# The slots of a weight ring, each lengthened by 16 bytes

### Which function is being tuned?

```python
def swiglu(x, w_gate, w_up, w_down):
    return (jax.nn.silu(x @ w_gate) * (x @ w_up)) @ w_down

def first_block(...):            # two layers: sparse attention, then a gated linear recurrence
    h = x
    for layer in range(2):
        mix = dsa_mixer(h, ...) if layer == 0 else hgrn2_mixer(h, ...)
        h = layer_norm(DEEPNORM_ALPHA * h + mix, ...)
        h = layer_norm(DEEPNORM_ALPHA * h + swiglu(h, ...), ...)
    return h

def second_block(x, ...):        # one layer: gated linear attention beside latent attention
    h = rms_norm_2(x, pre_mix_norm)
    proj = h @ w_in
    ...
    gates = jax.nn.sigmoid(h @ w_gate + b_gate)
    g_a, g_b = jnp.split(gates, 2, axis=-1)
    x = x + rms_norm_2((g_a * y_a + g_b * y_b) @ w_out, post_mix_norm)
    h = rms_norm_2(x, pre_ffn_norm)
    return x + rms_norm_2((jax.nn.silu(h @ w_ffn_gate) * (h @ w_ffn_up)) @ w_ffn_down, post_ffn_norm)

def reference(...):
    return second_block(first_block(x, ...), ...)
```

### Which lines change?

Each row of the ring gets four elements more than a tile fills, so that slot n begins 8208 n bytes behind slot 0 instead of 8192 n: at 0, 16, 32, 48, 0 and 16 bytes within 64. The instructions use the first 2048 elements of a row, as before. Behind `wh` and behind `wl` a gap of 32 bytes makes each ring's growth 128 bytes. The scratch of dynamic DMA is set to 8192 bytes.

```diff
 RING = 6
 TW = 2048
+ROW = TW + 4
...
-        wh = sb("wh", [P, RING, TW], F32R)
-        with nc.sbuf_tensor("stage", [P, RING, TW], F32) as stage:
-            pass
-        wl = sb("wl", [P, RING, TW], F32R)
+        wh = sb("wh", [P, RING, ROW], F32R)[:, :, 0:TW]
+        sb("gap_wh", [P, 8])
+        with nc.sbuf_tensor("stage", [P, RING, ROW], F32) as stage_rows:
+            stage = stage_rows[:, :, 0:TW]
+        wl = sb("wl", [P, RING, ROW], F32R)[:, :, 0:TW]
+        sb("gap_wl", [P, 8])
...
-    nc = bacc.Bacc("TRN2", target_bir_lowering=False, num_devices=1)
+    nc = bacc.Bacc("TRN2", target_bir_lowering=False, num_devices=1, dynamic_dma_scratch_size=8192)
```

### What does the profiler show before the change?

How to read it: one execution, slowest core, us unless ns; L and a number is a source line. 1 busy time by engine, 2 the same in 40 slices (tenths; PEclk the granted TensorE clock), 3 DMA queues, 4 the chain that set the end, 5 groups by cost and what they waited for, 6 DMA issues and landing times.

```text
span 1100.5 us, 15631 instructions
## 1 busy us (share of the span) xinstructions
PE 1074.5 (98%) x6604; PEld 939.6 (85%) x6604; DVE 403.0 (37%) x730; ACT 554.4 (50%) x741; POOL 775.8 (70%) x201
## 2 busy tenths in 40 slices
PE   8989999999999998999999999999999999999997
PEld 7867888888889997888888899999999988888886
DVE  5984311118743677511110051821184333111103
ACT  6583453443257876444434256465566356443520
POOL 5623698788578751888888868776675767988880
PEclk9999999999999998999999999999999999999999
DMA  9211665555455431575555446544452555555541
GB/s 364 89 39 43 238 222 187 191 191 183 146 208 191 155 116 58 201 259 191 191 180 172 146 159 227 187 160 149 158 188 78 197 185 211 190 184 173 183 150 39
DMA packets 27446, 186.46 MB, mean 169 GB/s; under 512 B 3168, under 2 KB 3424, under 8 KB 5872
## 3 DMA queue, kind: packets, MB, share of 16 engines
q1 hardware_dynamic: 25184, 178.83, 46.7%
q10 hardware_dynamic: 2192, 6.62, 1.8%
HBM read 184.39 MB, written 1.05 MB: 168 GB/s over the span
## 4 chain that ended last, share of the span: by engine, by line
PE 90%; DVE 7%; ACT 1%; DMA 1%; issue 0%; DVEq 0%; SPq 0%
PE ps L382 28%; PE ps L384 27%; PE ps L383 27%; PE ps L1271 1%; PE ps L1432 1%; DVE arena L1046 1%; PE ps L1136 1%; DMA stage<-in_tiles 1%; DVE arena L2306 1%; DVE arena L1062 1%; DVE arena L890 1%; DVE arena L1057 0%; DVE arena L868 0%; PE ps L2141 0%; PE ps L2142 0%
## 5 line engine op out<-in xcount | busy, mean ns | idle before, releaser
L366 POOL TENSOR_TENSOR wl<-stage,wh 128x2048 fp32r<-128x2048 f32 x166 | 763.5, 4621 | 287.0 <-ACT wh L362 256.9
L362 ACT ACTIVATE wh<-stage 128x2048 fp32r<-128x2048 f32 (+1 forms) x167 | 318.0, 1906 | 113.6 <-DMA stage<-in_tiles 112.9
L382 PE MATMUL ps<-wh,xh 128*128 128x512 f32 (+2 forms) x832 | 306.1, 368 | 0.9 <-DVE xl L1095 0.9
L384 PE MATMUL ps<-wh,xl 128*128 128x512 f32 (+2 forms) x832 | 302.0, 363 | 0.0
L383 PE MATMUL ps<-wl,xh 128*128 128x512 f32 (+2 forms) x832 | 301.7, 363 | 0.0
L382 PEld LDWEIGHTS ps<-wh,xh 128*128 128x128 f32 x832 | 157.3, 189 | 24.7 <-DVE xl L1095 1.2
L384 PEld LDWEIGHTS ps<-wh,xl 128*128 128x128 f32 x832 | 157.0, 189 | 24.9
L383 PEld LDWEIGHTS ps<-wl,xh 128*128 128x128 f32 x832 | 157.3, 189 | 23.2
L382 PE MATMUL ps<-xh,wh 128*128 128x256 f32 x464 | 133.1, 287 | 0.8 <-DVE wl L509 0.8
L384 PE MATMUL ps<-xh,wl 128*128 128x256 f32 x464 | 131.3, 283 | 0.0
L383 PE MATMUL ps<-xl,wh 128*128 128x256 f32 x464 | 131.3, 283 | 0.0
(11 more groups left out here) (379 smaller groups left out, 1171.2 us busy)
## 6 DMA issues: line engine op xcount, KB each, us to landing
stage<-in_tiles SPq DMA_DIRECT2D x167, 1024.0 KB, 4.9
arena<-in_ln_g ACTq DMA_DIRECT2D x4, 512.0 KB, 3.6
arena<-in_ln_b ACTq DMA_DIRECT2D x4, 512.0 KB, 4.9
arena<-in_x_t SPq DMA_DIRECT2D x1, 1024.0 KB, 5.5
x_res<-in_x SPq DMA_DIRECT2D x1, 1024.0 KB, 20.8
out<-x_res SPq DMA_DIRECT2D x4, 256.0 KB, 2.1
stage<-in_tiles SPq DMA_DIRECT2D x1, 544.0 KB, 8.9
arena<-in_pre_mix_norm ACTq DMA_DIRECT2D x1, 512.0 KB, 6.7
```

The lines of the kernel that those rows point to most:

```text
L362: nc.scalar.activation(wh[:, ring(n), part], stage[:, ring(n), part], ACT.Copy).then_inc(hi_done, 1)
L366: nc.gpsimd.tensor_tensor(wl[:, ring(n), :], stage[:, ring(n), :], wh[:, ring(n), :].bitcast(F32), ALU.subtract).then_inc(lo_done, 1)
L382: mm(out_, lh, rh, start=start, stop=False, skip_group_check=skip)
L384: return mm(out_, ll, rh, start=False, stop=stop, skip_group_check=skip)
```

### How fast was the old version?

| | before |
|---|---|
| median of 3 runs | 1102.02 us (1101.98 to 1102.41) |
| span of the profiled execution | 1100.5 us |
| TensorE matmuls | 1074.5 us busy, 98%, 6604 instructions |
| TensorE weight loads | 939.6 us, 85% (they overlap the matmuls) |
| GpSimd | 775.8 us, 70% |
| ScalarE | 554.4 us, 50% |
| VectorE | 403.0 us, 37% |
| DMA | 186.46 MB, 169 GB/s in the mean |

### What was expected?

The prediction took TensorE to bound the kernel. Displaced ring slots would cost +8 us where loaded and save 6 us where moving, about +2 us or 0 if place doesn't matter: about 1103 us, range 1092 to 1120 us.

### Did it help?

Run time stayed within half a per cent, up by 0.23%.

The changed kernel takes 1104.36 us (median of 13 runs, 1103.58 to 1105.12), the kernel before 1102.24 us (13 runs). The ratio is 1.0023, with a 95% interval of 1.0016 to 1.003: slower by 0.23%. The profiled execution has a span of 1102.4 us.

What follows compares the result with a forecast made beforehand.

Steps and rivals of the forecast that it cites:

- What bounds the kernel: Whole kernel: TensorE bounds it, busy for 98% of the span and making 90% of the chain that ended last.
- feeding the ring has slack: Ring's loads, copies and subtractions: growth by some tens of per cent at displaced starts would end nothing later.
- That matmul time depends on the operands' addresses: Matmuls with 512 columns of wh moving: 227 ns each with xh loaded, 233 ns with hh loaded.
- the place of each operand within 64 bytes: TensorE operands: a loaded one off its place costs 7 ns, a moving one off it saves 2 to 3 ns.
- The ring where it is loaded: Matmuls with a displaced ring slot loaded, four of six slots: 1160 at 7 ns more each, +8 us.
- The ring where it moves: Matmuls with a displaced ring slot moving, four of six slots: 2304 at 2.5 ns less each, -6 us.
- The sum: TensorE's matmuls over the ring: +8 us loaded and -6 us moving, about +2 us; 0 if place doesn't matter.
- either term alone: Ring matmuls: the loaded cost without a saving gives 1110 us; the moving saving alone gives about 1096 us.
- no change that counts: Kernel time: about 1103 us; chance 0.35 of staying within 0.2%, against 0.27 faster and 0.38 slower.

### Why the prediction came out right, by a sum whose terms were wrong

The main cause of the 0.23%: lengthening the ring changed the distances in SBUF between the ring and the activations, for every slot, and TensorE's time for a matmul depends on the distance between the slice that moves (the first operand in a name such as `ps<-wh,xh`) and the slice that is loaded beside it (the second). By the declared sizes, in the kernel before all distances between the ring and xh or xl are multiples of 512 bytes, and 512 columns of the ring move in 227.2 ns; after the change they take 231.3 ns. With the rings merely 128 bytes further apart and no slot displaced the kernel was slower still, by 0.37%; with 512 bytes it was as before (ratio 1.0004).

**What bounds the kernel.** I said that TensorE does and that feeding the ring has slack. That held: loads, copies and subtractions kept their times (5.0, 1.9 and 4.6 us), and the load queue still waited 1002.8 us for TensorE.

**That matmul time depends on the operands' addresses.** Also right, and read from the trace: 227 ns with xh loaded, 233 ns with hh. The failed step is what I made of it, the place of each operand within 64 bytes. Two explanations fitted those two numbers: hh lies 32 bytes off, and hh lies 288 bytes short of a multiple of 512 from the ring, where xh lies at one. Moving all tensors by 96 bytes exchanged the places and changed no time (ratio 1.0003). Moving only the arena, the block of SBUF in which hh, hl, oh and ol lie, so that hh came to a multiple of 512 (distance 0), took its matmuls from 233.3 to 227.1 ns and the kernel to 1096.82 us, 0.48% faster, with the ring untouched.

**The ring where it is loaded.** I charged 7 ns to each of 1160 matmuls of displaced slots, +8 us. They became faster instead: 120.7 to 118.8 ns in the mean over the 1392 with xh or xl moving, 1392 x 1.9 ns = 2.6 us less. Distance 0 isn't the best with 256 columns: in slot 4, which lies 64 and 192 bytes from the next slice loaded, the change brought them to 115.0 ns.

**The ring where it moves.** I credited 2.5 ns to each of 2304 matmuls, -6 us, from the 256-column groups with oh and lat_h. At 512 columns with xh or xl loaded the sign is the other: 4.05 ns x 1872 = 7.6 us more, in all six slots, the undisplaced slots 0 and 4 included (233.0 and 230.4 ns against 227.3 and 227.2). With hh loaded it is 1.84 ns x 936 = 1.7 us less, and with 256 columns moving 2.1 ns x 576 = 1.2 us less.

**The sum.** 7.6 - 2.6 - 1.7 - 1.2 = +2.1 us, and +2.12 us was measured between the medians. I had +8 - 6 = +2 us and forecast 1103 us, between that sum and no effect. That the number agrees is luck: two wrong terms cancel to what four measured ones cancel to. The range, 1092 to 1120 us, held the time for the better reason that it allowed for either term alone. I had said no change that counts; 0.23% lies just beyond the bound of 0.2%, on the slower side, to which I had given the highest chance (0.38), and its interval, 0.16 to 0.30%, reaches to both sides of that bound.

**A load beside a running matmul.** The Trainium skill's page "TensorE: Matmul & The Clock Gate", section "Step-by-step: what each phase is for", gives TensorE two independent read ports in SBUF and says: "Loading the next tile's weights doesn't steal SBUF read bandwidth from the running matmul." The runs here disagree in part: the same 512 columns took 233.3 or 227.1 ns when only the place of the loaded operand was changed. The measurement decides: where the loaded operand lies does change the running matmul's time. Whether the two reads meet in the memory or elsewhere no run shows.

**What stays open.** Distance 0 gives 227 to 228 ns in every kernel measured. Other distances do not give one time each: by the declared sizes, slot 0 of the ring, xh, xl, hh and hl lie at the same addresses in the changed kernel and in the one that only has gaps of 128 bytes behind its rings, yet slot 0 takes 233.0 and 231.6 ns with xh or xl loaded, and 233.1 and 231.2 ns with hh or hl loaded in the last down product. So the distance, worked out in this way, is not all that counts, or the addresses are not quite what the sizes say. Why a distance costs time, and what else counts, stays open.

### What carries over to other kernels?

When a tensor's rows or the gap behind it are changed, every tensor that is allocated later moves too: compare the distances between operands that TensorE reads together, not the place of the changed tensor alone. In this kernel, 512 moving columns were fastest when moving and loaded slices lay a multiple of 512 bytes apart, and one gap of 288 bytes, which no instruction uses, was worth 0.48%. A sum that meets the time is no proof of its terms: times by slot and by operand showed that the slot that changed most, slot 0 with 512 columns moving and xh or xl loaded (227.3 to 233.0 ns), had not been displaced at all.

### What did the runs show of the hardware that was not expected?

- 512 moving columns in fp32r take 227 to 228 ns from start to start at distance 0 within 512 bytes from the loaded slice, and 229 to 234 ns in the mean of a slot at the other distances tried, with the granted clock at 1.00 in both cases (at 1030 us and at 1076 us).
- With 256 moving columns the order is reversed: in the median 120 ns at distance 0 and 117 to 119 ns at most others. In the slot of the changed kernel whose distances are 64 and 192 bytes it is 113 ns in the median, 115.0 ns in the mean.
- In the kernel before, the time with hh or hl loaded is the same while the ring is being filled (233.3 ns at 1050 us) and when ScalarE, GpSimd and the DMA do nothing (233.2 ns at 1081 us).
- A start 16, 32 or 48 bytes behind a multiple of 64 cost nothing that the rows show in the loads (5.0 against 4.9 us), in ScalarE's copies (1906 ns in both) and in GpSimd's subtractions (4625 against 4621 ns).
